# Tanh forms, ten tile buffers and an earlier output projection in the attention stage of a two-layer backbone

### Which function is being tuned?

```python
def attend(q, k, v, scale):                     # per 128-query block
    s = jnp.einsum('bqhgd,bkhd->bhgqk', q * scale, k)
    return jnp.einsum('bhgqk,bkhd->bqhgd', jax.nn.softmax(s, axis=-1), v)

o = rmsnorm(attend(q0, k0, v) - lam * attend(q1, k1, v), subln_g) * (1 - lam_init)   # differential heads

y = ssm_scan(forward) + ssm_scan(backward) + u * ssm_d
g = jax.nn.gelu(y); z = g @ ssm_w_glu           # tanh form of gelu
out = z[..., :256] * jax.nn.sigmoid(z[..., 256:])

def layer(x, mod, p):                           # mod = silu(cond) @ w_ada + b_ada; 2 layers
    sh1, sc1, g1, sh2, sc2, g2 = jnp.split(mod, 6, axis=-1)
    h = rmsnorm(x, p['norm1_g']) * (1.0 + sc1) + sh1
    x = x + g1 * (jnp.concatenate([o_diff, o_gqa, o_ssm, o_mla], -1) @ p['w_out'])
    h = rmsnorm(x, p['norm2_g']) * (1.0 + sc2) + sh2
    a = jax.nn.relu(h @ p['mlp_w1'])
    return x + g2 * ((a * a) @ p['mlp_w2'])
```

### What was edited?

Sigmoid, gelu and the differential norm are written in another form. Gelu and gate use one Tanh activation each instead of Exp, Ln, Exp (the factor 1/2 is folded into the state-space output, which is scaled by 0.25, and the missing 1 is added by GpSimd or in the last VectorE operation). The differential norm's reciprocal root moves from ScalarE to a VectorE transpose, a GpSimd power over 16 columns and a transpose back; the last two units are normalised as all others are. The last half of the modulation tiles go through eight buffers in `Qr`, in the place of group 0's queries, and their loads wait for given attention steps. The output projection of group 0 becomes eight operations in the stage's own order, and three of the eight residual rows of group 1 are read before the gate is done. The scheduler has other parameters. Both value products of a unit's first step stay in that step, as before.

```diff
+LAST_FIRST = max(i for i, (u, k) in enumerate(STEPS) if UNITS[u][0] == 0)
+HALF = 2
+
+
+def tile_step(ada, n):
+
+    return LAST_FIRST + 1 + (n - ada // HALF) * 7 // 2
...
-            put(("adai", n + 2), ("ada", n))
+        if n >= ada // HALF:
+            put(("adai", n), ("pvo", tile_step(ada, n)), *([("ada", n - 8)] if n >= ada // HALF + 8 else []))
+        elif n >= 2:
+            put(("adai", n), ("ada", n - 2))
+    for f in range(8):
+        put(("ox", f), ("op", f))
...
-def attention_orders(ada, stage=215.0, step=1.05, first=40.0, urgent=3.0):
+def attention_orders(ada, stage=205.0, step=1.05, first=5.0, urgent=0.0):
...
+    main += [("op", f) for f in range(8)]
...
-    rank = {x: start_by(x) - (first if x[0] in ("ce", "co", "ke", "rr", "rt", "un", "dif", "dsq", "dsum", "drl", "dre", "dout") else 0.0)
+    rank = {x: start_by(x) - (first if x[0] in ("ce", "co", "ke", "rr", "rt", "un", "dif", "dsq", "dsum", "dt", "dr", "du", "dout") else 0.0)
...
+        elif x[0] == "op":
+            after = first_out + [("zout", 0, 0), ("zout", 1, 0)] + ([("co", len(UNITS) - 1), ("ke", len(UNITS) - 1)] if x[1] >= 3 else [])
...
-    adab = [Ur[:, i * 1024:(i + 1) * 1024].rearrange("p (c n) -> p c n", c=8) for i in range(2)]
+    adab = [t.rearrange("p (c n) -> p c n", c=8) for t in [Ur[:, i * 1024:(i + 1) * 1024] for i in range(2)] +
+            [Qr[:, i * 1024:(i + 1) * 1024] for i in range(8)]]
...
-        if name == "ral":
-            link(op, Db[u % 2], Db[u % 2], AF.Ln, [(v_un, (l, u, 1))])
-        elif name == "rae":
-            link(op, Db[u % 2], Db[u % 2], AF.Exp, [(a_ax, (l, "ral", u))], scale=-1.0)
-        elif name == "drl":
-            before = pair_of(u)[2]
-            link(op, R2, bank(7), AF.Ln, [(pe_ax, (l, "dsum", u))] + ([(v_un, (l, "dout", before))] if before is not None else []),
-                 scale=1.0 / 64, bias=epsc[:, 0:1])
-        elif name == "dre":
-            link(op, R2, R2, AF.Exp, [(a_ax, (l, "drl", u))], scale=-0.5)
-        elif name == "ye":
-            link(op, yt, yt, AF.Exp, [(g_ax, (l, "yk", u))], scale=-1.0)
-        elif name == "yl":
-            link(op, yt, yt, AF.Ln, [(a_ax, (l, "ye", u))], bias=one_col())
-        elif name == "yx":
-            link(op, yt, yt, AF.Exp, [(a_ax, (l, "yl", u))], scale=-1.0)
-        else:
-            t = glu_t[op[1]]
-            if name == "ze":
-                link(op, t, t, AF.Exp, [(v_ax, (l, "z2c") + op[1:])], scale=-1.0)
-            elif name == "zl":
-                link(op, t, t, AF.Ln, [(a_ax, (l, "ze") + op[1:])], bias=one_col())
-            elif name == "zx":
-                link(op, t, t, AF.Exp, [(a_ax, (l, "zl") + op[1:])], scale=-1.0)
+        if name == "yt":
+            link(op, yt, yt, AF.Tanh, [(g_ax, (l, "yz", u))])
+        elif name == "zt":
+
+            _, f, g = op
+            link(op, glu_t[f].rearrange("p (k s) -> p k s", s=8), bank(7).rearrange("p (s k) -> p k s", s=8), AF.Tanh,
+                 [(pe_ax, (l, "z2", f, g)), (g_ax, (l, "yg", 7))] + ([(v_ax, (l, "zout", f, g - 1))] if g else []))
...
+        elif op[0] == "dt":
+
+            u = op[1]
+            before = pair_of(u)[2]
+            for w in sDVE.new((pe_ax, (l, "dsum", u)), *([(v_un, (l, "dout", before))] if before is not None else [])):
+                dve.wait_ge(*w)
+            dve.transpose(out=R2, in_=bank(7)).then_inc(*v_un.mark((l, "dt", u)))
...
+            dve.transpose(out=R2, in_=sq16.unsqueeze(2).to_broadcast([128, 16, 32])).then_inc(*v_un.mark((l, "du", u)))
...
-            tt(by_token(Ht[:, 4 + f, g * 512:(g + 1) * 512]), bank(7).rearrange("p (s k) -> p k s", s=8), by_token(glu_t[f]), MUL).then_inc(
+            dve.scalar_tensor_tensor(out=by_token(Ht[:, 4 + f, g * 512:(g + 1) * 512]), in0=by_token(glu_t[f]), scalar=1.0,
+                                     in1=bank(7).rearrange("p (s k) -> p k s", s=8), op0=ADD, op1=MUL).then_inc(
...
         tl, t = ADA[l][n]
-        for w in sPOOL.new((pe_ada, ADA[l][n - 2]) if n >= 2 else (d_ud, (l, 1))):
-            pool.wait_ge(*w)
-        pool.dma_start(out=adab[n % 2], in_=wada_d[tl, t]).then_inc(*d_ada[n % 2].mark((l, n)))
+        half, b = len(ADA[l]) // HALF, ada_buf(l, n)
+        if n < half:
+            for w in sPOOL.new((pe_ada, ADA[l][n - 2]) if n >= 2 else (d_ud, (l, 1))):
+                pool.wait_ge(*w)
+        else:
+            for w in sPOOL.new((pe_pv_c, (l, tile_step(len(ADA[l]), n))), *([(pe_ada, ADA[l][n - 8])] if n >= half + 8 else [])):
+                pool.wait_ge(*w)
+        pool.dma_start(out=adab[b], in_=wada_d[tl, t]).then_inc(*d_ada[b].mark((l, n)))
...
+            pool.tensor_scalar(yt, yt, 1.0, None, op0=ADD).then_inc(*g_ax.mark((l, "y1", gp)))
...
+            pool.tensor_scalar(sq16, R2[:, 0:512:32], 1.0 / 64, EPS, op0=MUL, op1=ADD).then_inc(*g_un.mark((l, "dm", u)))
+            for w in sPOOL.new((g_un, (l, "dm", u))):
+                pool.wait_ge(*w)
+            pool.tensor_tensor(out=sq16, in0=sq16, in1=epsc[:, 3:4].to_broadcast([128, 16]), op=ALU.pow).then_inc(
+                *g_un.mark((l, "dr", u)))
...
-            elif g == 1:
-                for w in sSP.new((v_ax, (l, "zout", 1, 2))):
-                    sp.wait_ge(*w)
-            else:
+            elif g == 2:
...
-            for c in range(8):
-                for w in sSP.new((pe_pv_c, (l, back_step(g, c)))):
+            for n, c in enumerate(range(8) if g == 0 else (5, 6, 7, 0, 1, 2, 3, 4)):
+                if g == 1 and n == 3:
+                    for w in sSP.new((v_ax, (l, "zout", 1, 2))):
+                        sp.wait_ge(*w)
+                for w in sSP.new((pe_pv_c, (l, back_step(g, n)))):
                     sp.wait_ge(*w)
-                sp.dma_start(out=Xt[:, g, c, :], in_=src[:, g, c, :]).then_inc(*d_x[g].mark(("re", l) if c == 7 else ("re", l, c)))
+                sp.dma_start(out=Xt[:, g, c, :], in_=src[:, g, c, :]).then_inc(*d_x[g].mark(("re", l) if n == 7 else ("re", l, n)))
...
+                elif op[0] == "op":
+                    pe_oproj_tile(l, 0, op[1])
                 else:
                     pe_aux(l, op)
-            pe_oproj(l, 0)
...
+            act.preload_act_table_set(SET_TANH)
...
+            act.preload_act_table_set(SET_EXP)
...
+                if op[0] == "ox":
+                    dve_oproj_tile(l, 0, op[1])
+                else:
+                    dve_aux(l, op)
...
-            dve_oproj(l, 0)
```

More of the change, by code:

```diff
@@ L23 @@
 SET_SIN = "trig_and_small"
+SET_TANH = "exp_and_others"
 C_N1, C_N2, C_ADA, C_KVN, C_QN, C_GK, C_GQ, C_SUB, C_ALL = 0, 8, 16, 64, 65, 67, 68, 69, 70
@@ L200, in pair_of @@
     return first, (same[-1] if same else None), (before[-1] if before else None)
-ON_ACT = (len(UNITS) - 2, len(UNITS) - 1)
 KIND = dict(
@@ L209 @@
     dsum=("pe", 0.38, 0.22), z2=("pe", 0.59, 0.44), z1=("pe", 0.59, 0.44), ada=("pe", 0.34, 0.2),
-    exp=("act", 1.02, 0.93), ral=("act", 0.63, 0.53), rae=("act", 0.63, 0.53), drl=("act", 0.7, 0.6), dre=("act", 0.64, 0.54),
-    ye=("act", 0.52, 0.42), yl=("act", 0.61, 0.51), yx=("act", 0.52, 0.42), ze=("act", 0.63, 0.53), zl=("act", 0.72, 0.62),
-    zx=("act", 0.63, 0.53),
+    exp=("act", 1.02, 0.93), dt=("dve", 0.71, 0.64), dr=("pool", 0.8, 0.8), du=("dve", 0.7, 0.63),
+    op=("pe", 1.9, 1.72), ox=("dve", 0.76, 0.69), yt=("act", 0.52, 0.42), zt=("act", 0.62, 0.52),
     ce=("dve", 0.76, 0.69), ke=("act", 0.56, 0.46), co=("dve", 1.4, 1.33), rr=("dve", 0.53, 0.46), rt=("dve", 0.7, 0.63), dif=("dve", 0.79, 0.72),
     dsq=("dve", 0.8, 0.73), dout=("dve", 0.8, 0.73), dec=("dve", 0.9, 0.83), T=("dve", 1.08, 1.01), scan=("dve", 1.65, 1.58),
-    HT=("dve", 1.6, 1.53), ys=("dve", 0.54, 0.47), z2c=("dve", 0.69, 0.62), zout=("dve", 0.69, 0.62), adac=("dve", 0.21, 0.14),
+    HT=("dve", 1.6, 1.53), ys=("dve", 0.54, 0.47), zout=("dve", 0.69, 0.62), adac=("dve", 0.21, 0.14),
     un=("pool", 1.29, 1.29), W=("pool", 1.04, 1.04), HP=("pool", 2.0, 2.0), ysq=("pool", 0.95, 0.95), yw=("pool", 0.58, 0.58),
-    yz=("pool", 0.99, 0.99), yk=("pool", 1.17, 1.17), yg=("pool", 1.1, 1.1), adai=("pool", 0.57, 0.57), wo=("pool", 0.56, 0.56))
-SIGNAL, TILE_LANDS, PARAMS_LAND, YG_LANDS = 0.15, 4.6, 8.0, 20.0
-FREES = dict(S="T", y="ys", dsum="drl", z2="z2c", z1="zout", ada="adac")
+    yz=("pool", 0.99, 0.99), y1=("pool", 0.58, 0.58), yg=("pool", 1.1, 1.1), adai=("pool", 0.57, 0.57), wo=("pool", 0.56, 0.56))
+SIGNAL, TILE_LANDS, PARAMS_LAND, YG_LANDS = 0.15, 7.0, 8.0, 20.0
+FREES = dict(S="T", y="ys", dsum="dt", z2="zt", z1="zout", ada="adac")
 ODD_LATER = False
+LAST_FIRST = max(i for i, (u, k) in enumerate(STEPS) if UNITS[u][0] == 0)
+HALF = 2
+def tile_step(ada, n):
+    return LAST_FIRST + 1 + (n - ada // HALF) * 7 // 2
 def attention_work(ada):
@@ L236, in attention_work @@
         put(("ke", u), ("pve", LAST[u]), *old)
-        end = "rae" if u in ON_ACT else "rt"
-        put(("ral" if u in ON_ACT else "rr", u), ("co", u))
-        put((end, u), ("ral" if u in ON_ACT else "rr", u))
```

(119 more changed lines are left out.)

### What did one profiled run look like?

The page is one execution under the profiler, slowest core; times in us unless marked ns, Lnnn a source line. Parts: engine busy times, 40 slices in busy tenths (PEclk is TensorE's granted clock), DMA queues, the critical chain, the costliest instruction groups (busy, mean ns, idle before and its releaser), DMA issues.

```text
span 1859.8 us, 25830 instructions; the slowest of 8 cores (1832.1 to 1859.8 us)
## 1 busy us (share of the span) xinstructions
PE 1556.4 (84%) x7766; PEld 703.4 (38%) x7766; DVE 1033.7 (56%) x1917; ACT 898.7 (48%) x1311; POOL 510.0 (27%) x658
## 2 busy tenths in 40 slices
PE   1658668899869999999998677788987899999995
PEld 0334224334323444444443222334432344444441
DVE  5673576867634765566336156698574464233334
ACT  3634558899961422021125366789997140302113
POOL 4255604647620002222500410375651000000000
PEclk9887889999978999999999888999998999999997
DMA  9954706325568052333332840533524502422203
GB/s 168 239 140 112 97 2 127 78 51 104 90 132 188 1 114 48 66 69 68 73 96 97 184 90 3 117 68 68 112 45 102 146 6 41 88 47 48 46 1 136
DMA packets 95141, 163.15 MB, mean 88 GB/s; under 512 B 36784, under 2 KB 55856, under 8 KB 89248
## 3 DMA queue, kind: packets, MB, share of 16 engines
q0 software_dynamic: 37616, 76.11, 26.2%
q1 hardware_dynamic: 57392, 85.40, 14.5%
HBM read 195.55 MB, written 42.01 MB: 128 GB/s over the span
## 4 chain that ended last, share of the span: by engine, by line
PE 57%; DVE 14%; DMA 9%; issue 8%; ACT 7%; POOL 4%; SPq 1%; DVEq 0%; ACTq 0%; POOLq 0%
PE pp L2027 18%; PE pp L2003 17%; PE pp L1560 6%; PE pp L1580 5%; DMA Ur<-wada 2%; DVE Qr L889 2%; PE pp L1307 2%; PE pp L1981 2%; DMA Xr<-xpark 2%; PE pp L705 1%; ACT Xr L1594 1%; DMA Xr<-xT 1%; DVE Xr L1779 1%; ACT Nr L699 1%; DVE Qr L1473 1%
## 5 line engine op out<-in xcount | busy, mean ns | idle before, releaser
L1594 ACT ACTIVATE Xr<-pp 128x1024 bf16<-128x1024 f32 x416 | 409.5, 1022 | 68.1 <-PE pp L1560 65.3
L2027 PE MATMUL pp<-Kr,Vr 128*128 128x512 bf16 x1536 | 338.8, 382 | 0.0
L2003 PE MATMUL pp<-Hr,Vr 128*128 128x512 bf16 x1536 | 338.4, 380 | 0.1
L2013 ACT ACTIVATE Vr<-pp 128x512 bf16<-128x512 f32 x192 | 114.3, 597 | 440.5 <-PE pp L2003 427.2
L1580 PE MATMUL pp<-Xr,Vr 128*128 128x512 bf16 (+1 forms) x896 | 263.1, 367 | 21.3 <-ACT Xr L1611 11.4
L1560 PE MATMUL pp<-Qr,Kr 128*128 128x512 bf16 (+1 forms) x896 | 251.9, 369 | 31.7 <-DVE Qr L1473 15.8
L2036 DVE SCALAR_TENSOR_TENSOR Xr<-pp,mod_sb,Xr 128x512 f32<-128x512 f32 x192 | 143.2, 750 | 161.3 <-PE pp L2027 160.6
L2027 PEld LDWEIGHTS pp<-Kr,Vr 128*128 128x128 bf16 x1536 | 151.0, 99 | 183.1 <-issue 5.8
L2003 PEld LDWEIGHTS pp<-Hr,Vr 128*128 128x128 bf16 x1536 | 150.2, 98 | 180.7 <-issue 2.7
L2019 DVE TENSOR_TENSOR Kr<-Vr 128x512 bf16<-128x512 bf16 x192 | 89.3, 473 | 191.9 <-ACT Vr L2013 191.9
L1307 PE MATMUL pp<-Hr,Xr 128*128 128x512 bf16 x480 | 135.8, 437 | 24.6 <-DVE Xr L1433 11.3
(11 more groups left out here) (216 smaller groups left out, 2027.7 us busy)
## 6 DMA issues: line engine op xcount, KB each, us to landing
Vr<-w POOLq DMA_DIRECT2D x32, 1024.0 KB, 10.4
Ur<-wada POOLq DMA_DIRECT2D x80, 256.0 KB, 4.8
Xr<-xT SPq DMA_DIRECT2D x4, 2048.0 KB, 14.9
Xr<-prm_dr SPq DMA_DIRECT2D x16, 512.0 KB, 4.4
Xr<-tab_dr SPq DMA_DIRECT2D x16, 384.0 KB, 5.1
xpark<-Xr SPq DMA_DIRECT2D x3, 2048.0 KB, 6.3
yT<-Xr SPq DMA_DIRECT2D x3, 2048.0 KB, 6.3
Xr<-win POOLq DMA_DIRECT2D x20, 256.0 KB, 7.8
```

The source lines that it names most:

```text
L1594: act.activation(out=pT[i % 3], in_=PP[i % 2][:, :], func=AF.Exp, scale=UNITS[u][1]["sc"]).then_inc(*a_ex.mark((l, i)))
L2003: ins = pe.matmul(bank(b), lhsT=W1V[n % 4][:, c, m0:m0 + 128], rhs=Ht[:, c, g * 512:(g + 1) * 512], start=(c == 0), stop=(c == 7))
L2013: act.activation(out=rl[n % 4], in_=bank(PBANK["w1", l, q, g, j]), func=AF.Relu).then_inc(*a_rl.mark((l, q, g, j)))
L2027: ins = pe.matmul(bank(b), lhsT=W2V[2 + j // 4][:, j % 4, f * 128:(f + 1) * 128], rhs=aT[:, j, g * 512:(g + 1) * 512], start=(j == 0), sto ...
```

### What were the times without the change?

| | us |
|---|---|
| median of 3 runs (1860.51 to 1936.47) | 1862.52 |
| profiled execution: its time / span of its slowest core (core 6) | 1861.38 / 1859.8 |
| busy: PE / DVE / ACT / POOL | 1556.4 / 1033.7 / 898.7 / 510.0 |
| layer 0: first exponential starts, last ends, first MLP matmul | 278.33, 544.02, 615.87 |
| layer 1: the same | 1169.29, 1422.32, 1495.36 |
| ACT busy, 380 to 420 us | 38.7 of 40 |
| PE busy, 380 to 420 us | 36.4 of 40 |
| exponentials in 420 to 460 us / in 500 to 540 us | 35 / 23 |
| DMA moved in 566 to 589 us | 223 GB/s, engines full |

### What happened to the run time?

New time over old: 0.9845, so faster.

| | before | after |
|---|---|---|
| median | 1862.52 us (1873.34 us with the run beside the changed kernel's) | 1833.61 us (1831.67 to 1924.42) |
| ratio to before | | 0.9845, 95% interval 0.9814 to 0.9877 |
| profiled execution: its time / span | 1861.38 / 1859.8 us | 1835.23 / 1834.0 us (core 4) |

The kernel is 1.55% faster, some 29 us. Forecast were 74 us. The ranges beside the medians, and the median of 1873.34 us, hold runs in a slower state of the chip, which the ratio leaves out.

A forecast was written before the change was run, and what follows sets the result against it. The prediction took ScalarE as the densest engine inside the two attention stages, with full DMA engines at their end. Its savings, 12 + 12 + 14 + 18 + 18 = 74 us, gave 1788 us, range 1752 to 1826 us.

The forecast's parts named there:

- forecast 38 us shorter: Attention streams, both layers: 12 us per layer from less ScalarE work plus 14 us in layer 0 from modulation tiles.
- 6 small GpSimd chains: Attention stages, per layer: added work listed as going elsewhere than ScalarE, beside 12 VectorE transposes and two table loads; no time given.
- 12 us per layer for ScalarE's 27 us less: Attention stages: fewer helper activations free about 27 us of ScalarE per layer; only about 12 counted, VectorE and TensorE being busy.
- 14 us in layer 0 for tiles that no longer come late: Layer 0's stream: ten buffers, loads tied to attention steps, free some 14 us of waits for modulation tiles.
- 18 us per layer for the tail: Attention stage's end: residual rows loaded ahead and output projection moved earlier save 18 us per layer, DMA engines still full.
- 14 us of the output projection: Attention stage's end: 14 us of group 0's output projection moves into the waits before it.
- the danger I named: Attention stages: new order and VectorE's added transposes hold TensorE at PSUM banks, 25 us lost per layer; slower given 0.03.
- VectorE as 75 to 90% busy in the stages: Attention stages: VectorE and TensorE both 75 to 90% busy, the reason for counting only 12 of 27 us per layer.
- The 1865 us: Whole kernel: time given if TensorE is held at PSUM banks and the stage's DMA end stays bound; slower given 0.03.

### Why was the prediction wrong?

The direction was right and the size was not: 1788 us were forecast, with a range of 1752 to 1826 us, and 1833.6 us came. I call stream the time from the start of a layer's first exponential to the start of its last, and tail the time from there to the first matmul of the MLP. The streams were forecast 38 us shorter, both layers together, and became 3.5 and 3.4 us longer. The tails were forecast 18 us shorter per layer and became 18.9 and 16.4 us shorter.

**The main cause: an operation four times longer than the order was planned for.** The change moves the differential norm's reciprocal root to GpSimd, as a power over 128x16. The prediction counted it among "6 small GpSimd chains" and gave it no price. This is the step that failed. The power takes 2.94 us, 12 times, and a small multiply-and-add (0.2 to 0.3 us) goes before it, while the scheduler had 0.8 us for both. VectorE's transpose back stands in a fixed order and waits for it, for 20.8 us in all, and all that stands behind it waits too. One such place in layer 1, in the timeline of the changed kernel (start us, us, what; in brackets the idle time before and what ended it):

```profile
1235.66 3.22 POOL L1899 TENSOR_TENSOR Xr<-Xr,epsc_sb 128x16 f32<-128x16 f32 x1
...
1238.99 0.71 DVE L1756 STREAM_TRANSPOSE Nr<-Xr 128x512 f32<-128x512 f32 x1 [1.60 <-POOL Xr L1899]
...
1242.60 0.59 PE L1580 MATMUL pp<-Qr,Kr 128*128 128x512 bf16 x2
...
1245.34 0.22 DVE L1821 TENSOR_SCALAR mod_sb<-pp,cols_sb 128x2 f32<-128x2 f32 x1
...
1245.96 0.72 PE L1657 MATMUL pp<-Xr 128*128 128x192 bf16 x4 [2.56 <-DVE mod_sb L1821]
...
1246.91 1.06 PE L1580 MATMUL pp<-Qr,Kr 128*128 128x512 bf16 x2
...
1248.12 1.02 ACT L1614 ACTIVATE Xr<-pp 128x1024 bf16<-128x1024 f32 x1 [3.76 <-PE pp L1580]
```

The power runs 3.2 us and VectorE stands 1.6 us for it. VectorE then works without a gap for 5.6 us and so comes late to the copy that frees the PSUM bank. TensorE stands 2.6 us for that copy with the next scores queued behind, and ScalarE waits 3.8 us for them. The wait has a second price: from 1246 to 1249 us, right behind TensorE's 2.6 us of idling, its granted clock was 0.51, the lower of its two levels (1.2 GHz), and the two score matmuls took 1.06 us instead of 0.59. The Trainium skill says, in TensorE: Matmul & The Clock Gate, "Step-by-step: what each phase is for", that matmuls stay in program order; this place shows the effect, scores that wait 2.6 us behind a matmul they have nothing to do with.

Two runs show the cause. With a multiplication in the power's place, and the same order, the kernel took 1813.1 us, 20.5 us less. With the power kept and its true length, 3.4 us with the small instruction before it, told to the scheduler (and 1.17 instead of 0.58 us for an addition of the gelu), it took 0.9752 of the time of before instead of 0.9845, some 17 us less. So the power's work is affordable; this order, planned with the wrong length, was not. How the new order does it is shown only in part: VectorE's waits for the power fell from 20.8 to 13.2 us, and the other 10 us or so were not followed. The gelu's wrong length, 0.58 us for an addition that takes 1.20, cannot be the main cause, as the order planned with it stayed in the kernel with the multiplication.

**12 us per layer for ScalarE's 27 us less.** ScalarE's time does count, at about half its length: with some 16 us of it per layer put back, by doing each tanh three times, the streams grew by 8.3 and 6.8 us. No run takes ScalarE's work out alone, so whether the 27 us were worth all of the 12 is not shown.

**14 us in layer 0 for tiles that no longer come late.** The waits went, but they were shorter on most cores than this term. In the kernel before, TensorE waited for tiles in layer 0's stream 5.5 to 13.1 us, by core, with a median of 8.5; the 14 us came from rows of core 6, which waited longest (us, times, longest):

```profile
PE pp L802 <- DMA Ur<-wada: 13.1, 8, 6.4
```

In the changed kernel it is 1.1 us at most. The waits had counted: the core with 5.5 us of them had a stream of 256.3 us, the one with 13.1 us a stream of 264.7. So my estimate is some 8 us of the 14, at the median core. The ten buffers alone are not what took the waits away: with all tiles through two buffers in the changed kernel they were 2.3 us at most, and layer 0's stream took 258.1 us, against 258.4 us with ten buffers and the gate behind the stream. The buffers' worth lies elsewhere: with two, most of the gate was planned behind the last steps of layer 0, the tail went from 53.2 to 85.5 us, and the kernel took 1863.9 us, no less than before. They are needed for layer 0's gain, by way of the plan. Layer 1 kept 11 us of gain without them.

**18 us per layer for the tail.** It measured 18.9 and 16.4 us, but not by the steps I named, so the number is right by luck. I had 14 us of the output projection move into waits of the stage; none did, and the projection's first matmul still comes behind the last exponential, on every core. The gate, which stood between the last exponential and the projection, now lies inside the stream. In layer 0 the projection began 18.5 us after the start of the last exponential in the kernel before and 2.4 us after it in the changed kernel (medians of the cores). With the gate inside the stream, the residual's last rows are asked from 540.0 us on (core 4) instead of 562.4 (core 6), which keeps them off the projection. With the gate put back behind the stream the tails grew by 16.2 and 11.7 us, and VectorE stood 13.6 us for a residual load again. That leaves 2.7 and 4.7 us for all else, the three rows asked earlier among it.

**What was left out: the gate's move costs the stream.** I booked the tail's gain and the stream's as if they were independent. The kernel with the gate put back behind the stream has streams that are 5.4 and 3.4 us shorter.

The streams missed the forecast by 45 us (6.9 longer instead of 38 shorter). The power accounts for 22 us of it (13.6 and 8.5) and the gate for 9 us, each from a run of its own; that they add is my reading, since the runs were not combined. Without both the streams would be 24 us shorter than before, so the other 14 us are what the terms for ScalarE and for the tiles were booked too high together. No run divides the 24 us between the two. They are 15.5 us in layer 0 and 8.5 us in layer 1, where hardly a tile was waited for (1.7 us at most). That fits some 8 us per layer for ScalarE and some 8 us for the tiles, an estimate.

VectorE's new transposes, with which TensorE would be held at PSUM banks, were the danger I named. TensorE was held there, but behind the power. With the six transposes back of each layer replaced by small copies, on top of the power left out, the ratio was 0.9743 against 0.9729; the six towards the power were not tested. I had also read VectorE as 75 to 90% busy in the stages. It was 66% from 278 to 544 us and 70% from 1169 to 1422 us; TensorE was 86 and 87%. The 1865 us that I gave for this danger do not follow from its terms: 25 us lost per layer, with the 38 us of the streams won and the tails as before, make some 1874 us.

### What carries over to other kernels?

Where engines run in a fixed, planned order, measure each new instruction before the plan is made: one wrong length on an engine that is 30% busy cost 17 to 20 us here, and correcting two numbers of the plan brought 17 us back. When work moves from a stage's end into its body, book it twice, as a gain there and as a cost here. Ask every core how long its engine stood for a DMA before booking the wait as a gain (here 5.5 to 13.1 us, and the rows read were those of the 13.1), and then what sets the pace when it is gone.

### What did the runs show of the hardware?

A GpSimd TENSOR_TENSOR of 128x16 takes 2.94 us as a power and 0.215 us as a multiplication, 14 times less at the same shape. At one shape a GpSimd TENSOR_SCALAR with one operation was also slower than one with two. The gelu's addition of 1, and its multiply-and-add, both in place, in the changed kernel:

```profile
L1891 POOL TENSOR_SCALAR yt_sb<-yt_sb x16: 1177/1204/1485, 325.5 to 1345.5; 128x384 f32<-128x384 f32 x16
...
L1881 POOL TENSOR_SCALAR yt_sb<-yt_sb x16: 507/512/689, 318.9 to 1341.8; 128x384 f32<-128x384 f32 x16
```

1.20 us for one operation, 0.51 us for two; the kernel before had a maximum as its single operation there, with 1.17 us. The Trainium skill's GPSIMD Engine Reference, "Engine selection", calls GpSimd with one input roughly line-rate. The second row fits that, as VectorE's own TENSOR_SCALAR of 128x384, out of PSUM, took 0.56 us; for the first the measurement decides.
